# Encoder block with 16 experts: the last expert's last down pieces by output blocks, its row work in three parts, and three finished tiles in the expert input's memory

**Trace summary.** The page is one execution under the profiler, slowest core; times in us unless marked ns, Lnnn a source line. Parts: engine busy times, 40 slices in busy tenths (PEclk is TensorE's granted clock), DMA queues, the critical chain, the costliest instruction groups (busy, mean ns, idle before and its releaser), DMA issues. The chain is left out here.

```text
span 2693.8 us, 53857 instructions
## 1 busy us (share of the span) xinstructions
PE 2606.6 (97%) x22588; PEld 2372.4 (88%) x22588; DVE 1963.9 (73%) x2361; ACT 1692.7 (63%) x2527; POOL 1108.9 (41%) x781
## 2 busy tenths in 40 slices
PE   7999999989959999999999999999999999999997
PEld 6666776665549999999999999999999999999997
DVE  6233256674668788888878888787878878788787
ACT  4366345562127676676767677676766767677675
POOL 2224201134125364452736346263644627354354
PEclk9999999999969999999999999999999999999998
DMA  7311312124557898979889897988988798898887
GB/s 188 76 46 32 74 37 44 36 85 150 168 199 274 314 313 297 330 256 342 293 319 315 292 333 258 340 294 314 322 293 322 269 330 304 311 323 289 317 299 285
DMA packets 365898, 652.18 MB, mean 242 GB/s; under 512 B 26599, under 2 KB 94055, under 8 KB 365623
## 3 DMA queue, kind: packets, MB, share of 16 engines
q1 hardware_dynamic: 349483, 605.63, 64.5%
q0 software_dynamic: 16176, 43.12, 6.3%
HBM read 612.81 MB, written 36.94 MB: 241 GB/s over the span
## 5 line engine op out<-in xcount | busy, mean ns | idle before, releaser
L1986 DVE TENSOR_TENSOR wl<-stg,wh 128x2048 bf16<-128x2048 f32 (+1 forms) x544 | 1241.0, 2289 | 256.6 <-ACT wh L1476 251.8
L1476 ACT ACTIVATE wh<-stg 128x2048 fp32r<-128x2048 f32 (+1 forms) x544 | 1010.9, 1861 | 196.2 <-PE S L1104 71.4
L2379 POOL TENSOR_TENSOR hx<-hh,hx 128x320 fp32r<-128x320 f32 x176 | 385.6, 2191 | 805.9 <-ACT hx L1529 805.6
L1101 PE MATMUL S<-X,wh 128*128 128x320 f32 x3760 | 591.0, 312 | 1.3 <-DVE X L1995 1.3
L1101 PEld LDWEIGHTS S<-X,wh 128*128 128x128 f32 x3760 | 557.1, 189 | 1.7 <-DVE X L1995 1.7
L1147 PE MATMUL S<-hx,wh 128*128 128x320 f32 x1892 | 312.6, 313 | 0.5 <-DVE yTs L2034 0.5
L1101 PE MATMUL OG<-X,wh 128*128 128x320 f32 x1872 | 298.2, 311 | 1.2 <-DVE gg L2016 1.2
L1104 PE MATMUL S<-Xb,wl 128*128 128x160 bf16 x3760 | 290.1, 233 | 0.0
L1147 PEld LDWEIGHTS S<-hx,wh 128*128 128x128 f32 x1892 | 280.8, 188 | 0.9 <-issue 0.6
L1101 PEld LDWEIGHTS OG<-X,wh 128*128 128x128 f32 x1872 | 277.4, 188 | 1.6 <-issue 1.4
L1104 PEld LDWEIGHTS S<-Xb,wl 128*128 128x128 bf16 x3760 | 258.9, 98 | 12.0
(11 more groups left out here) (316 smaller groups left out, 3803.5 us busy)
## 6 DMA issues: line engine op xcount, KB each, us to landing
stg<-in_w_gate_dram SPq DMA_DIRECT2D x80, 2048.0 KB
stg<-in_w_up_dram SPq DMA_DIRECT2D x80, 2048.0 KB
stg<-in_w_down_dram SPq DMA_DIRECT2D x64, 2048.0 KB
stg<-in_w_down_dram SPq DMA_DIRECT2D x32, 1536.0 KB
stg<-in_w_gate_dram SPq DMA_DIRECT2D x16, 1024.0 KB
stg<-in_w_up_dram SPq DMA_DIRECT2D x16, 1024.0 KB
w_st<-in_w_in_dram SPq DMA_DIRECT2D x20, 512.0 KB, 4.0
yt<-mixed SPq DMA_DIRECT2D x10, 512.0 KB, 5.4
```

The lines of the kernel that those rows point to most:

```text
L1101: pe.matmul(out, w, x, start=first, stop=False, skip_group_check=True)
L1476: act.activation(piece_conv(wh, g), piece_stage(g), ACT.Copy).then_inc(rounded, 1)
L1986: dve.tensor_tensor(piece_conv(wl, g), piece_stage(g), piece_conv(wh, g).bitcast(F32), ALU.subtract).then_inc(split, 1)
L2379: pool.tensor_tensor(hx[:, f, CT:2 * CT], hh[:, :, :], hx[:, f, 0:CT].bitcast(F32), ALU.subtract).then_inc(hidden_ready, 1)
```

**Starting point.**

- median of 3 runs: 2697.51 us (2696.32 to 2697.77)
- profiled execution, first to last instruction: 2693.8 us
- TensorE busy in it: 2606.6 us (97%)
- VectorE, ScalarE, GpSimd busy: 1963.9, 1692.7, 1108.9 us
- mean granted TensorE clock: 0.988

**Computes.**

```
def expert(args):
    idx_e, g_e, wg, wu, wd = args
    xe = xt[idx_e]
    he = jax.nn.silu(xe @ wg) * (xe @ wu)
    return (he @ wd) * g_e[:, None].astype(xt.dtype)

ye = lax.map(expert, (idx, gates, w_gate, w_up, w_down))
out = jnp.zeros_like(xt).at[idx.reshape(-1)].add(ye.reshape(-1, D))
...
x = x + expert_choice_ffn(rms_norm(x, ffn_norm_w[l]), ...)
...
return rms_norm(x, final_norm_w)
```

**Change tried.** Line numbers of the kernel after are up to some 40 higher (DVE's split L1986 becomes L2018, ACT's rounding L1476 becomes L1493).

1. Tiles `fin0` to `fin2` move to the memory of the expert input `X`, `Xb` (85 to 97 KB), which no one reads once gate and up of the last expert are done; `fin3` to `fin6` take the stages' memory in another layout. SP loads 0 to 2 once 22 pieces are done, 3 to 5 at the split of piece 27 and 6 at that of piece 29.
2. Squares of tiles 0 to 2 move from iteration 28 to 26, of 3 and 4 from 29 to 28, of 5 and 6 from 30 to 29. Norms of 0 and 1 move from 28 to 26, of 2 from 29 to 27, of 3 and 4 from 30 to 28, of 5 and 6 from 31 to 30.
3. The last expert's pieces 32 and 33 go by output blocks: blocks 0 and 1 of both, then block 2, then block 3.
4. The last half is evicted in three parts, and the rows' squares and the product with the norm's weight come in parts.

```
-fin = [... for t, o in enumerate((136, 140, 144, 152, 156, 160, 164, 106, 110, 200))]
+fin = [... for t, o in enumerate((85, 89, 93, 136, 140, 144, 152, 106, 110, 200))]
-SQUARES_AT = {14: (7,), 18: (8,), GU + 1: (9,), NPC - 6: (0, 1, 2), NPC - 5: (3, 4), NPC - 4: (5, 6)}
+FIN_X = (0, 1, 2)
+SQUARES_AT = {14: (7,), 18: (8,), GU + 1: (9,), NPC - 8: (0, 1, 2), NPC - 6: (3, 4), NPC - 5: (5, 6)}
...
+            sp.wait_ge(pieces_done, (NE - 1) * NPC + GU)
+            for t in FIN_X:
+                final_rows(t)
             sp.wait_ge(split, (NE - 1) * NPC + PIECE_END[NLD - 4] + 1)
-            for t in range(FIN_EARLY[0]):
-                if t == 3:
-                    sp.wait_ge(split, (NE - 1) * NPC + PIECE_END[NLD - 3] + 1)
+            for t in (3, 4, 5):
                 final_rows(t)
+            sp.wait_ge(split, (NE - 1) * NPC + PIECE_END[NLD - 3] + 1)
+            final_rows(6)
...
+                    elif e == NE - 1 and k == NPC - 2:
+                        down_highs(e, (k, k + 1), (0, 1), False)
+                        down_lows(e, (k, k + 1), (0, 1), True).then_inc(tail_done, 1)
+                    elif e == NE - 1 and k == NPC - 1:
+                        down_lows(e, (k - 1, k), (2,), False)
+                        down_highs(e, (k - 1, k), (2,), True).then_inc(tail_done, 1)
+                        down_lows(e, (k - 1, k), (3,), False)
+                        down_highs(e, (k - 1, k), (3,), True).then_inc(pieces_done, 2)
...
+            def row_squares(n, q0, q1):
+                act.wait_ge(rows_added, q1)
+                cols = slice(256 * q0, 256 * q1)
+                act.activation(sq3[:, cols], xe[:, cols], ACT.Square, accum_out=row_ss[:, n:n + 1])
+                act.activation(sq_s[:, cols], xes[:, cols], ACT.Square, accum_out=row_ss[0:CS, 3 + n:4 + n]).then_inc(rows_sq, 1)
+
+            act.wait_ge(tail_done, 1)
+            tail_copies(0, 2)
+            row_squares(0, 0, 2)
+            act.wait_ge(tail_done, 2)
+            tail_copies(2, 3)
             act.wait_ge(pieces_done, NE * NPC)
+            tail_copies(3, 4)
+            row_squares(1, 2, 3)
+            row_squares(2, 3, 4)
...
+            tail_sums(0, 2)
+            dve.wait_ge(rows_added, 2)
+            dve.tensor_tensor(xw[:, 0:512], xe[:, 0:512], fnb[:, 0:512], ALU.mult)
+            tail_sums(2, 3)
             add_rows(2)
+            tail_sums(3, 4)
             add_rows(3)
-            sample_squares(1)
-            dve.tensor_tensor(xw[:, :], xe[:, :], fnb[:, :], ALU.mult).then_inc(rows_weighted, 1)
+            dve.wait_ge(rows_added, 4)
+            dve.tensor_tensor(xw[:, 512:D], xe[:, 512:D], fnb[:, 512:D], ALU.mult).then_inc(rows_weighted, 1)
```

More of the change, by code:

```diff
@@ L170 @@
 FIN_ORDER = tuple(t for g in FIN_GROUPS for t in g)
-SQUARES_AT = {14: (7,), 18: (8,), GU + 1: (9,), NPC - 6: (0, 1, 2), NPC - 5: (3, 4), NPC - 4: (5, 6)}
-NORMS_AT = {GU + 2: (8,), GU + 3: (9,), NPC - 6: (0, 1), NPC - 5: (2,), NPC - 4: (3, 4), NPC - 3: (5, 6)}
+FIN_X = (0, 1, 2)
+SQUARES_AT = {14: (7,), 18: (8,), GU + 1: (9,), NPC - 8: (0, 1, 2), NPC - 6: (3, 4), NPC - 5: (5, 6)}
+NORMS_AT = {GU + 2: (8,), GU + 3: (9,), NPC - 8: (0, 1), NPC - 7: (2,), NPC - 6: (3, 4), NPC - 4: (5, 6)}
 LOWS_FIRST = (GU + 1, GU + 3, GU + 5, GU + HALF + 2, GU + HALF + 4)
@@ L320, in build @@
     rsx = after("rsx", [P, 2 * TT], F32)
+    row_ss = ssx[:, TT:TT + 6]
     nmax = after("nmax", [P, 2 * TT], F32)
@@ L403, in build @@
     ohs = at("ohs", [P, 2, P], BF16, 126 * K + 512)
-    fin = [at(f"fin{t}", [P, D], F32, o * K) for t, o in enumerate((136, 140, 144, 152, 156, 160, 164, 106, 110, 200))]
+    fin = [at(f"fin{t}", [P, D], F32, o * K) for t, o in enumerate((85, 89, 93, 136, 140, 144, 152, 106, 110, 200))]
     sq_s = at("sq_s", [CS, D], F32, 168 * K)
@@ L492, in build @@
     ysum_ready, yturned, y_copied = sem("ysum_ready"), sem("yturned"), sem("y_copied")
+    tail_done = sem("tail_done")
     fin_in = [sem(f"fin_in{t}") for t in range(TT)]
@@ L495, in build @@
     fin_out, fin_out_s = sem("fin_out"), sem("fin_out_s")
-    rows_added, rows_sq, rows_sq_s, rows_rstd = sem("rows_added"), sem("rows_sq"), sem("rows_sq_s"), sem("rows_rstd")
+    rows_added, rows_sq, rows_rstd = sem("rows_added"), sem("rows_sq"), sem("rows_rstd")
     rows_weighted, rows_done, rows_done_s = sem("rows_weighted"), sem("rows_done"), sem("rows_done_s")
@@ L1165, in down_lows @@
                         mm.then_inc(pieces_done, 1)
+                return mm
             def down(e, ks, cs, lows_first=False):
@@ L1222, in _ @@
                             y_turn(e, q)
[L1223 to L1226, removed]
+            pe.wait_ge(ysum_ready, (NE - 1) * KT + 6)
+            pe.wait_ge(rows_added, 1)
+            y_turn(NE - 1, 2)
+            pe.wait_ge(ysum_ready, (NE - 1) * KT + 8)
+            pe.wait_ge(rows_added, 2)
+            y_turn(NE - 1, 3)
         @block.scalar
@@ L1495, in fin_square, with tail_copies @@
                     act.wait_ge(fin_sq, n)
-                act.activation((sq_e if t in FIN_EARLY else sq3)[:, :], fin[t][:, :], ACT.Square, accum_out=ssx[:, t:t + 1]).then_inc(fin_sq, 1)
+                act.activation((sq_e if t in FIN_EARLY + FIN_X else sq3)[:, :], fin[t][:, :], ACT.Square, accum_out=ssx[:, t:t + 1]).then_inc(fin_sq, 1)
+            def tail_copies(c0, c1):
+                act.activation(ylo[:, c0:c1, :], down_banks(NE - 1, 4 + c0)[:, c0 % 2:c0 % 2 + c1 - c0, CT:2 * CT],
+                               ACT.Copy).then_inc(lows_copied, c1 - c0)
             def low_copies(e, j):
@@ L1516, in _ @@
                     g, j = e * NPC + k, (k - 1) % NPC
-                    if g:
+                    if g and g < NE * NPC - 1:
                         act.wait_ge(pieces_done, g)
+                        if e == NE - 1 and j == GU + HALF - 1:
+                            act.wait_ge(fin_sq, 6)
                         low_copies(e if k else e - 1, j)
@@ L1544, in _ @@
                             fin_square(t)
-            act.wait_ge(pieces_done, NE * NPC)
[L1546 to L1552, removed]
+            act.wait_ge(fin_sq, TT)
+            def row_squares(n, q0, q1):
[8 more added lines that the diff above has]
+            tail_copies(2, 3)
+            act.wait_ge(pieces_done, NE * NPC)
+            tail_copies(3, 4)
+            row_squares(1, 2, 3)
+            row_squares(2, 3, 4)
             act.wait_ge(rows_weighted, 1)
             act.wait_ge(rows_rstd, 1)
-            act.wait_ge(rows_sq, 2)
+            act.wait_ge(rows_sq, 3)
             act.activation(xe[:, :], xw[:, :], ACT.Copy, scale=rsx[:, TT:TT + 1]).then_inc(rows_done, 1)
@@ L2083, in _, with tail_sums @@
                             add_rows(1)
[L2085 to L2093, removed]
+            def tail_sums(c0, c1):
+                dve.wait_ge(lows_copied, (NE - 1) * EVICTS + GU + 4 + c1)
+                if c0 == 0:
+                    dve.wait_ge(yturned, 4 * (NE - 1) + 2)
+                both = down_banks(NE - 1, 4 + c0)
+                m = slice(c0 % 2, c0 % 2 + c1 - c0)
+                dve.tensor_tensor(yTe[:, c0:c1, :], both[:, m, 0:CP], ylo[:, c0:c1, 0:CP], ALU.add)
+                dve.tensor_tensor(yTs[:, c0:c1, :], both[:, m, CP:CT], ylo[:, c0:c1, CP:CT],
+                                  ALU.add).then_inc(ysum_ready, c1 - c0)
+            tail_sums(0, 2)
+            dve.wait_ge(rows_added, 2)
+            dve.tensor_tensor(xw[:, 0:512], xe[:, 0:512], fnb[:, 0:512], ALU.mult)
+            tail_sums(2, 3)
             add_rows(2)
+            tail_sums(3, 4)
             add_rows(3)
-            sample_squares(1)
-            dve.tensor_tensor(xw[:, :], xe[:, :], fnb[:, :], ALU.mult).then_inc(rows_weighted, 1)
+            dve.wait_ge(rows_added, 4)
+            dve.tensor_tensor(xw[:, 512:D], xe[:, 512:D], fnb[:, 512:D], ALU.mult).then_inc(rows_weighted, 1)
             dve.wait_ge(rows_rstd, 1)
@@ L2394, in _ @@
                 fin_scale(g)
+            c = slice(TT, TT + 2)
+            sums = row_ss.rearrange("p (c n) -> p n c", c=2)
             pool.wait_ge(rows_sq, 2)
[L2396 to L2399, removed]
+            own(pool.tensor_tensor(rsx[:, c], sums[:, 0, :], sums[:, 1, :], ALU.add))
+            pool.wait_ge(rows_sq, 3)
+            own.wait()
+            own(pool.tensor_tensor(rsx[:, c], rsx[:, c], sums[:, 2, :], ALU.add))
             own.wait()
```

**Forecast.** TensorE, busy nearly all the span, plus what follows its last matmul was taken as the bound. Stand 5.7, clock 1.5, relay 0 and rows' root -0.6 gave +6.6 us on 2697.5: 2704.1 us, range 2701.0 to 2707.4.

**Outcome.** Change in run time: +0.24%.

The change is slower: 2702.44 us (median of 16 runs) against 2696.36 us (16 runs), ratio 1.0024 with a 95% interval of 1.0017 to 1.0031. That is 6.1 us; the prediction said 6.6 us, 2704.1 us with a range of 2701.0 to 2707.4. Of the 1.7 us between 2704.1 and 2702.44, 1.15 are the starting point: the median of before was 2697.51 us in three runs and is 2696.36 in sixteen.

A forecast was written before the change was run, and what follows sets the result against it.

The forecast's parts named there:

- Tile loads: Loads of tiles 0 to 2: issued 3.9 us earlier, landings unchanged behind the same weight bytes, about 10 us after issue.
- ACT's squares ahead of the rounding of piece 30: On ACT, squares waiting for tiles delay this rounding until 2660.05, just covered by 0.45 us before DVE's split.
- Root of tiles 0 and 1: Two POOL instructions ahead of DVE's norms: 0.97 us with DVE standing, upper bound 2.32 us.
- Stand: TensorE's wait for DVE's sums before blocks 2 and 3 of pieces 28 and 29: +5.7 us, bounds 3.7 to 7.05.
- Clock: TensorE's granted clock falls from 1.00 to 0.50 after standing: +1.5 us, bounds 0 and 2.5.
- the two windows: Trace stretches at low and high TensorE clock, 15 matmuls in 3.42 us against 34 in 3.41, read as losing 1.9 us.
- The end: From TensorE's last weight matmul to the rows' root: relay 0 and root -0.6 us, together -0.6 us.
- The relay: Turns, additions, sum and squares between TensorE's end and the rows' root: 4.75 us as before, bounds -0.7 and +0.5.
- A bound that was wrong: Lower bound of TensorE's stand: 3.7 us, if tiles land 3.9 us earlier and the root precedes the split's end.
- the rival built on the bound: Tiles land as much earlier as issued, DVE pays for norms alone: +4.6 us, 2702.1 us, no measurable change; chance 0.13.
- The sum: Whole kernel: 5.7 + 1.5 + 0 - 0.6 = +6.6 us, giving 2704.1 us.
- The 3.7 us between span and median: Median of the runs above the profiled span of the kernel before; the forecast was added to the median of 2697.5 us.

The follow-up runs named there:

- norms behind: The whole change, but norms of tiles 0 to 6 in their old iterations, behind the sums of the first down half; ratio 1.0022 to the kernel before.
- loads ahead: The whole change, but SP issues the loads of tiles 0 to 2 ahead of the last weight load; ratio 1.0019 to the kernel before.
- filled run: The whole change plus 32 unused matmuls on TensorE where it stands for the sums; ratio 1.0017 to the kernel before.
- tiles alone: Kernel before with only parts 1 and 2 of the change (tiles' places, loads, squares, norms), old end; 2703.73 us against 2695.85, ratio 1.0025.
- tail alone: Kernel before with only parts 3 and 4 of the change (output blocks, evictions and row work in parts); ratio 1.0001 to the kernel before.
- old schedule: The whole change with early loads, but squares and norms of tiles 0 to 6 in their old iterations; ratio 1.0004 to the kernel before.
- norms between: The change with squares and norms in old iterations, but norms of tiles 5 and 6 moved among the end's sums; ratio 0.9999 to the kernel before.

**Why the prediction was right.**

- **Tile loads: as predicted.** Issued at once behind the last weight load, they land 10.2 to 11.7 us after their issue ("about 10 us" was the sign given). Counted from the issue of that weight load (2643.71 before, 2640.47 after) tile 0 landed 10.8 us later in the trace of before and 10.6 us later in the change: unchanged, as the prediction took it.
- **ACT's squares ahead of the rounding of piece 30: as predicted,** with ACT's wait ended by a DMA. The prediction had it covered by 0.45 us, and it was, by 0.47 (rounding done at 2656.63, split from 2657.10); with the norms out of the way it costs 3 us by itself (a stand of 3.40 us for 0.46 in the run with the norms behind).
- **Root of tiles 0 and 1: as predicted,** 1.05 us from 2653.62 to 2654.67, beside a standing DVE, for 0.97. The Trainium skill's rule ("SBUF — State Buffer", "Who interferes with whom") agrees with the rows shown here: in the run with the loads ahead the first of the two took 2.00 us beside the split, and ended with it.
- **Stand: right in kind, 1 us too large.** 5.7 us were predicted (its times, 2664.7 and 2658.92, give 5.8), 4.67 measured. The chain itself is as predicted: from the start of the first square to TensorE's restart it is 10.08 us for 10.2, with 1.84 us of DVE standing for the 2 us and 3.7 us of norms as they were. What is smaller is the distance between the weight stream and ACT and TensorE: tile 0 landed 4.6 us after the start of the rounding of piece 29 in the trace of before and 3.6 us in that of after. In the other runs whose loads were issued in the order of before or of the change that distance is between 3.3 and 4.7 us, so it is a scatter between executions, which the prediction did not carry. It read TensorE's wait of 0.46 us from one execution with DVE late; against those with DVE early the stand adds 5.3 us.
- **Clock: as predicted,** 1.46 us for 1.5. The filled run shows the cause. In the tiles alone the low clock lasted longer, and the 16 matmuls took 4.19 us to the next group. The size was partly luck, as the earlier trace rows was misread: the two windows do not hold "the same matmuls". In the second one TensorE goes over to shorter ones:

```profile
793.39 7.04 PE L1101 MATMUL S<-X,wh 128*128 128x320 f32 x32 [1.28 <-DVE X L1995]
800.27 2.39 PE L1104 MATMUL S<-Xb,wl 128*128 128x160 bf16 x32
```

  Of its 34, only 16 are of the first kind, passed in the 2.19 us up to 800.27. Like for like, 3.42 us at the low clock lose an estimated 1.4 us (15 of them take 2.05 us at the high one), not 1.9.
- **The end: 0.65 us more gained than predicted** (-1.25 for -0.6). The relay took 4.27 us instead of the 4.75 of before, which was predicted unchanged, and the root 1.25 us instead of 2.02. What the prediction did not see is that DVE must be clear of its norms for this gain: in the runs with a stand of 0.45 us or none the new end is 0.05 to 1.9 us longer than the old one, not shorter.
- **A bound that was wrong:** "3.7 (tiles 3.9 us earlier, since ACT then starts the squares at 2651.8 and the root is ready before the split of piece 29 ends)". In the run with the loads ahead the root began 0.34 us into that split and was ready 0.9 us behind its end. By these rows the rival built on the bound (tiles landing early) would have paid an estimated 4.6 us for DVE (3.7 and 0.9), not 3.7; the times of that run (+5.2 us by medians) cannot tell the two apart.
- **The sum: nearer than its terms.** The stand was put too high and the gain at the end too low, so the two traces give 4.9 us for the 6.6 of the forecast. That the timed runs say 6.1 is in part that DVE was late in the trace of before (5.5 us against a trace with DVE early); the rest lies within the interval and is not explained.
- The 3.7 us between span and median, which the prediction took as lying around the span, are mostly scatter: 2.1 to 2.2 us lie around it in every run of the kernel before whose span is on record, and 1.9 to 2.0 in those of the change. This shifted nothing, since only the difference was added.

**What to carry to other kernels.**

Look for the wait of a few tenths on the bounding engine before moving work: it tells which list has next to no slack (another execution may show no wait there at all), and an instruction put ahead of it is paid in full, here 1.4 us of standing for a norm of 1.3 us, with the low clock behind the stand on top. A table entry that moves work one iteration earlier moves it ahead of whatever the other engines wait for in that iteration; what it waits for itself (a load, a root on another engine) comes along. And a part that looks good in a profile may owe that to a stall elsewhere: run it alone.

**What was unexpected of the hardware.**

- A GpSimd instruction of 128x2 elements took 0.19 us alone and 2.00 us when it began beside DVE's split (2.28 us), and ended 0.06 us after it. In the trace of the change another, started 0.02 us after a split, took 2.32 us. So in these rows a small instruction on GpSimd costs what is left of DVE's large one.
- TensorE's clock fell behind stands of 3.72, 5.06, 5.08 and 5.13 us, and did not behind one of 3.40 us, in one execution of each. That is no threshold: in the end, where TensorE only turns rows, it also fell in the tail alone, the old schedule and the norms between, with waits of 1.8 to 1.9 us, and not in the norms behind, with the same wait (1.92 us).
- In the run with the loads ahead SP needed 3.66 us to issue the first of the three loads (0.34 to 0.54 us in the other traces), with three weight loads under way. In the change two were under way when it issued its first, and that took 0.54 us.
